# The next pair's modulation weights fetched piece by piece on GpSimd

## The chip, the core and the metric

The kernel runs on one NeuronCore of a Trainium2 chip. The metric is the device time of one execution, in microseconds (us). The core has five engines, each with its own instruction stream: TensorE (PE, matmuls and transposes), VectorE (DVE), ScalarE (ACT), GpSimd (POOL) and SyncE (SP, which here only issues DMAs). They meet at semaphores. SyncE's DMAs go into a hardware queue (q1), GpSimd's into a software queue (q0). The same 16 DMA engines serve both. All data are 32-bit floats.

## The reference

Two blocks run one after the other on x (512 tokens of 1024). The first has two layers of latent attention and dilated attention with gates. The second, also of two layers, is modulated: each layer takes six vectors from a condition vector, and a mixer and a mixture of experts use them.

```python
def adaln(cond, mod_w, mod_b):
    m = jax.nn.silu(cond) @ mod_w + mod_b          # mod_w of a layer: 1024 x 6144
    return jnp.split(m, 6, axis=-1)
...
def reference(...):
    x = first_block(x, norm_g, w_in, q_norm_g, kv_norm_g, w_uq, w_ukv, w_out, final_g)
    return second_block(x, c_2, ctx_2, c_ctx_2, mod_w_2, mod_b_2, ...)
# in second_block, for each layer i:
        sh1, sc1, g1, sh2, sc2, g2 = [m[:, None, :] for m in adaln(c, mod_w[i], mod_b[i])]
        # and, in layer 0, for the context tokens:
            csh1, csc1, cg1, csh2, csc2, cg2 = adaln(c_ctx, mod_w[i], mod_b[i])
```

The products with `mod_w` depend on the condition alone, not on x, so the kernel makes them on GpSimd while the other engines run the first block.

## The kernel before

`first_block` builds the instruction streams of the first block, one function per engine, and `program` puts them and those of `second_block` into one block. TensorE's order is written out by hand. `pa_ready` counts its finished projections, and SyncE's loads wait for it: a weight buffer is loaded again when the projection that last read it is done.

The start: SyncE issues x[0] (L267), small constants, the weights `w_cq` of the first projection in two halves (L271, L272), x[1] to x[3] (L274), and then, without waiting, the weights and tables that follow. ScalarE squares a tile of x (L786), VectorE scales it (L975), TensorE transposes it (`turn_h`, L443), and `project_cq` multiplies it with `w_cq` (L456). The second tile's projection stands behind the transposes of the second and the third tile. Ahead of all that TensorE runs 13 matmuls on ones (L430).

GpSimd's stream (L376 to L424): first it waits for `cs_ready`, which ScalarE sends when the silu of the two condition vectors stands in `cs`. Then it goes through 28 pairs of column groups of `mod_w`: 12 pairs for each of two layers with the condition c, and 4 more pairs of layer 0 with the context's condition. A pair has two pieces (b = 0, 1) of 1024 x 256 weights, 1 MB each, which lie in the two places of `wm`. For each piece `multiply` (L390 to L402) waits for the piece (`m_loaded[b]`), multiplies its 8 slices with `cs` (L395, 8 instructions), folds 8 slices to 4, 2 and 1 (L399 and L401, 7 instructions, all 128x256), and the result in `macc` is stored to a scratch tensor in HBM (L411, 128 KB). At the end of a pair GpSimd waits until both stores have landed (`m_stored`, L412). Its last steps in the first block are the fill of `ys`, a 12 MB scratch tensor (L423), and the wait for that.

Who needs it: SyncE waits for all 56 stores (L349), then loads the sums back in five pieces (`sums_in`), with the load of `w_out` and others behind it in its stream. VectorE waits for the same count in `fold_columns`, and for `ys_filled` ahead of the first `summed_columns`. Late in each layer SyncE waits for the last near projection (L340) and then issues `w_gb`, two `w_qk` and one `w_v` at once, 1 MB each (L341, L255, L248).

Of the kernel before, what the change touches and what calls it, by code (L numbers as in the profile page):

```python
# [11 lines left out]
ds = bass.ds  # L12

P = 128
S, D = 512, 1024
NT, KD = S // P, D // P
DEPTH = 2
# [19 lines left out]
MODW = 6 * D  # L37
MCH = 256
MACC = 2 * MODW + 2 * D
# [19 lines left out]
def first_block(nc, d, keep, stack, sems):  # L59
# [8 lines left out]
    def sem(name):  # L68
        return sems.enter_context(nc.semaphore(name))
# [6 lines left out]
    def by(v, *sizes):  # L76
        if len(sizes) == 1:
            return v.rearrange("p (a n) -> p a n", a=sizes[0])
        if len(sizes) == 2:
            return v.rearrange("p (a b n) -> p a b n", a=sizes[0], b=sizes[1])  # L80
        return v.rearrange("p (a b c n) -> p a b c n", a=sizes[0], b=sizes[1], c=sizes[2])
# [53 lines left out]
    wm = by(wm_flat, 2, KD)  # L135
# [35 lines left out]
    m_loaded = [sem(f"m_loaded{b}") for b in range(2)]  # L171
# [66 lines left out]
    def on(name):  # L238
        def keep_it(f):
            engines[name] = f  # L240
            return f
        return keep_it

    if True:
# [137 lines left out]
        @on("gpsimd")  # L382
        def _(pool):


            mod_v = d["mod_w"].rearrange("l (k p) n -> l p k n", p=P)

            def first(ap):
                return ap.rearrange("a p k n -> p (a k) n")

            def multiply(b, row, loaded):
                pool.wait_ge(m_loaded[b], loaded)
                c_all = cs[:, row * KD:(row + 1) * KD].rearrange("p (k o) -> p k o", o=1)
                for k in range(KD):
                    nc.gpsimd.tensor_tensor(wm[:, b, k], wm[:, b, k], c_all[:, k].to_broadcast([P, MCH]), ALU.mult)  # L395
                pool.drain()
                for n in (4, 2):
                    for k in range(n):
                        nc.gpsimd.tensor_tensor(wm[:, b, k], wm[:, b, k], wm[:, b, n + k], ALU.add)  # L399
                    pool.drain()  # L400
                nc.gpsimd.tensor_tensor(macc[:, b], wm[:, b, 0], wm[:, b, 1], ALU.add)  # L401
                pool.drain()  # L402

            def pair(layer, col, out, row, n):

                for b in range(2):
                    pool.dma_start(wm[:, b], first(mod_v[layer, :, :, ds(col + b * MCH, MCH)]))\  # L407
                        .then_inc(m_loaded[b], 16)
                for b in range(2):
                    multiply(b, row, 16 * n + 16)  # L410
                    pool.dma_start(d["macc"][:, ds(out + b * MCH, MCH)], macc[:, b]).then_inc(m_stored, 16)  # L411
                pool.wait_ge(m_stored, 32 * n + 32)  # L412

            pairs = MODW // (2 * MCH)
            pool.wait_ge(cs_ready, 1)
            with pool.Fori(0, DEPTH) as l:
                with pool.Fori(0, pairs) as i:
                    pair(ds(l, 1), i * (2 * MCH), l * MODW + i * (2 * MCH), 0, l * pairs + i)
            with pool.Fori(0, 2 * D // (2 * MCH)) as i:
                pair(slice(0, 1), i * (2 * MCH), 2 * MODW + i * (2 * MCH), 1, DEPTH * pairs + i)  # L420
            pool.wait_ge(const_loaded, 48)
            ys = d["ys"].rearrange("(c p) n -> p c n", p=P)
            pool.dma_start(ys, qtab[:].rearrange("p (o h) n -> p o (h n)", o=1).to_broadcast(list(ys.shape))).then_inc(ys_filled, 16)  # L423
            pool.wait_ge(ys_filled, 16)  # L424
# [2526 lines left out]
```

## Time and profile before

| | us |
|---|---|
| runs of the kernel before, median of 3 | 2024.22 (2020.77 to 2026.27) |
| the profiled execution, its own time | 2023.61 |
| its span in the trace | 2022.0 |
| TensorE busy | 1977.7 (98% of the span) |
| GpSimd busy | 731.3 (36%) |
| VectorE busy | 750.9 (37%) |
| ScalarE busy | 561.8 (28%) |
| moved by the GpSimd queue q0 | 103.82 MB |
| moved by the SyncE queue q1 | 216.98 MB |

All times of rows are counted from the start of the span. The time of an execution is 1.6 us longer than its span. An engine's busy time does not count the issue of DMAs as work on the path of others, and a DMA's time to landing runs from its issue to its semaphore. "Idle before" is the time in which the engine stood still just ahead of an instruction, with what ended it.

### The profile page before, as it was taken

The page shows a single profiled execution, that of the slowest core. Times are in us where ns is not written, and L with a number is a line of the kernel's source. Part 1 is how long each engine was busy: PE and PEld are TensorE (multiplying, and loading weights), DVE is VectorE, ACT ScalarE, POOL GpSimd, SP SyncE. Part 2 cuts the span into 40 slices and gives each one's busy share as a digit, 9 for nine tenths or more (in the row PEclk, how much of TensorE's full clock was granted, in tenths as well). Part 3 has the DMA queues.
Part 4 walks back from the last instruction along what each step waited for, and adds up shares of the span by engine and source line. Part 5 has one row for each costly group of instructions (what it writes and reads, how often), then busy time and mean ns, then how long its engine had stood idle before and what let it go on. Part 6 is the DMA issues. An engine that isn't in the chain of part 4 may idle for free.

```text
span 2022.0 us, 28519 instructions
## 1 busy us (share of the span) xinstructions
PE 1977.7 (98%) x10560; PEld 1193.9 (59%) x10560; DVE 750.9 (37%) x1628; ACT 561.8 (28%) x1227; POOL 731.3 (36%) x1057
## 2 busy tenths in 40 slices
PE   9999999999999999999999999999999899989999
PEld 6544556655455455566554556547887444448886
DVE  1344443343112344433464637435222411444223
ACT  3234342215121443422152216422111311122110
POOL 1757576757575667676400121001100100001001
PEclk9999999999999999999999999998999999999999
DMA  7332434243354434332754220108996621139995
GB/s 289 113 123 81 139 127 154 69 180 120 114 196 146 162 106 138 125 132 90 280 227 167 78 83 1 64 32 321 375 365 231 242 83 42 63 132 359 364 367 209
DMA packets 74035, 338.03 MB, mean 167 GB/s; under 512 B 8712, under 2 KB 11206, under 8 KB 59334
## 3 DMA queue, kind: packets, MB, share of 16 engines
q1 hardware_dynamic: 41688, 216.98, 29.0%
q0 software_dynamic: 27920, 103.82, 14.7%
q10 hardware_dynamic: 4320, 15.73, 1.9%
q8 instruction: 76, 1.25, 0.2%
q14 instruction: 31, 0.25, 0.0%
HBM read 292.47 MB, written 44.04 MB: 166 GB/s over the span
## 4 chain that ended last, share of the span: by engine, by line
PE 91%; DVE 4%; DMA 2%; issue 2%; ACT 1%; DVEq 1%; SPq 0%; POOL 0%; ACTq 0%; POOLq 0%
PE psA L464 25%; PE psA L1844 11%; PE psA L1728 9%; PE psA L456 9%; PE psA L1765 6%; PE psA L627 5%; PE psSO L1874 5%; PE psT L443 3%; PE psA L505 3%; PE psSO L534 3%; PE psSO L544 2%; PE psT L1839 1%; DVE pool_mem L2694 1%; PE psSO L565 1%; PE psSO L600 1%
## 5 line engine op out<-in xcount | busy, mean ns | idle before, releaser
L464 PE MATMUL psA<-gB,pool_mem 128*128 128x512 f32 x1024 | 455.3, 597 | 0.0
L464 PEld LDWEIGHTS psA<-gB,pool_mem 128*128 128x128 f32 x1024 | 189.5, 190 | 224.2 <-issue 224.2
L395 POOL TENSOR_TENSOR pool_mem<-pool_mem,cs 128x256 f32<-128x256 f32 x448 | 271.3, 640 | 126.6 <-DMA pool_mem<-in_mod_w 126.0
L399 POOL TENSOR_TENSOR pool_mem<-pool_mem 128x256 f32<-128x256 f32 x336 | 246.2, 762 | 30.2 <-issue 22.3
L1844 PE MATMUL psA<-pool_mem 128*128 128x128 f32 x1952 | 224.2, 275 | 0.0
L1844 PEld LDWEIGHTS psA<-pool_mem 128*128 128x128 f32 x1952 | 221.6, 192 | 1.9 <-issue 1.9
L1728 PE MATMUL psA<-pool_mem 128*128 128x512 f32 (+1 forms) x528 | 208.8, 554 | 5.8 <-DVE pool_mem L2298 2.3
L456 PE MATMUL psA<-pool_mem,gB 128*128 128x256 f32 (+2 forms) x768 | 189.6, 403 | 1.6 <-ACT gB L797 1.6
L456 PEld LDWEIGHTS psA<-pool_mem,gB 128*128 128x128 f32 x768 | 143.9, 190 | 43.5 <-issue 7.1
L1728 PEld LDWEIGHTS psA<-pool_mem 128*128 128x128 f32 x528 | 99.3, 190 | 109.4 <-issue 99.5
L1679 POOL DMA_INDIRECT pool_mem<-xs_scratch,idx x4 | 3.9, 968 | 361.9 <-DVE idx L2432 361.3
L1874 PE MATMUL psSO<-pool_mem 128*128 128x512 f32 x256 | 115.4, 593 | 1.2 <-DVE pool_mem L2504 1.2
L1765 PE MATMUL psA<-pool_mem 128*128 128x512 f32 x256 | 113.9, 595 | 0.8 <-issue 0.8
L627 PE MATMUL psA<-pool_mem 128*128 128x512 f32 x256 | 111.9, 594 | 0.0
L2163 ACT ACTIVATE pool_mem<-psT,mT,amul 128x128 f32<-128x128 f32 x128 | 48.2, 456 | 211.8 <-DVE pool_mem L2511 98.2
L443 PEld LDWEIGHTS psT<-ident,pool_mem 128*128 128x128 f32 x624 | 73.9, 141 | 55.3 <-issue 44.8
L407 POOL DMA_DIRECT2D pool_mem<-in_mod_w x56 | 50.4, 905 | 129.7 <-issue 122.5
L443 PE MATMUL psT<-ident,pool_mem 128*128 128x128 f32 x624 | 88.5, 274 | 6.1 <-ACT pool_mem L852 2.6
L996 DVE LOAD_MASK_SELECT pool_mem<-psA x48 | 0.7, 14 | 242.2 <-PE psA L464 242.2
L1670 POOL COPY idx<-idx 128x1 int32 x28 | 5.8, 208 | 231.9 <-PE psT L1839 231.9
L2511 DVE TENSOR_TENSOR pool_mem<-psSO,gB 128x512 f32<-128x512 f32 x60 | 39.2, 687 | 131.6 <-DMA ys_scratch<-pool_mem 122.1
L852 ACT ACTIVATE pool_mem<-pool_mem,rl 128x512 f32<-128x512 f32 x128 | 84.7, 710 | 7.7 <-DVE rl L1039 7.6
(329 smaller groups left out, 2435.8 us busy)
## 6 DMA issues: line engine op xcount, KB each, us to landing
pool_mem<-in_w_gu SPq DMA_DIRECT2D x32, 2048.0 KB, 9.8
pool_mem<-in_mod_w POOLq DMA_DIRECT2D x56, 1024.0 KB, 7.9
pool_mem<-in_w_dn SPq DMA_DIRECT2D x32, 1024.0 KB, 13.3
pool_mem<-in_w_qk SPq DMA_DIRECT2D x24, 1024.0 KB, 5.1
ys_scratch<-pool_mem ACTq DMA_DIRECT2D x30, 512.0 KB, 9.7
ys_scratch<-pool_mem POOLq DMA_DIRECT2D x1, 12288.0 KB, 44.5
pool_mem<-in_odd_w_in SPq DMA_DIRECT2D x5, 2048.0 KB, 13.9
pool_mem<-in_w_out SPq DMA_DIRECT2D x4, 2048.0 KB, 8.2
```

Of the source, the lines that this page charges most:

```text
L395: nc.gpsimd.tensor_tensor(wm[:, b, k], wm[:, b, k], c_all[:, k].to_broadcast([P, MCH]), ALU.mult)
L399: nc.gpsimd.tensor_tensor(wm[:, b, k], wm[:, b, k], wm[:, b, n + k], ALU.add)
L443: m = nc.tensor.transpose(psT[:, e % 2, tile(i)], block_in, ident[:])
L456: m = nc.tensor.matmul(psA[:, n % 2, 0:cols], hT[:, k, tile(t)], w[:, k, :], start=(k == 0), stop=(k == KD - 1))
L464: m = nc.tensor.matmul(psA[:, n % 2, :], w(i), src[:, k, :], start=(i == 0), stop=(i == len(ks) - 1))
L505: m = nc.tensor.matmul(psA[32 * t:32 * t + 32, n % 2, 0:2 * P], around(hT_wide[:, k, :])[:, c, t], near_w[:, k, :], start=(k == 0), stop=( ...
L627: m = nc.tensor.matmul(psA[:, half, :], mixT[:, k, tile(t)], width(OUT_SLOT[half], 512)[:, k, :], start=(k == 0), stop=(k == KD - 1))
L852: nc.scalar.activation(prob[:, h, 0:keys], prob[:, h, 0:keys], ACT.Copy, scale=rl[:, h:h + 1]).then_inc(p_normed, 1)
L1728: m = nc.tensor.matmul(psA[:, n % 2, 0:width], lhs, rhs, start=(i == 0), stop=(i == len(pairs) - 1))
L1765: m = nc.tensor.matmul(psA[:, half, :], mixT[:, k, tile(t)], halves[half][0][:, k, :], start=(k == 0), stop=(k == KD - 1))
L1844: m = nc.tensor.matmul(out, gu_w[w][:, k, tile(r)], xgT[:, b, k, :], start=(i == 0), stop=(i == KD - 1))
L1874: m = nc.tensor.matmul(psO[:, half, :], hid[:, b, tile(k)], down_w[w][:, k, half * 512:half * 512 + 512], start=(k == 0), stop=(k == 1))
```

## The change

The fetch of a piece leaves the head of a pair. `fetch(layer, col, b)` issues one piece. The two fetches of the first pair now stand ahead of the wait for `cs_ready`. Inside a pair, as soon as piece b has been multiplied and folded, the same piece of the next pair is fetched into its place, and only then is the sum of b stored. The loop over layers is gone: there are three loops one behind the other (12, 12 and 4 pairs), each one turn shorter, with its last pair written out behind it, whose fetches are those of the next part (none behind the very last).

```diff
-            def pair(layer, col, out, row, n):
-
-                for b in range(2):
-                    pool.dma_start(wm[:, b], first(mod_v[layer, :, :, ds(col + b * MCH, MCH)]))\
-                        .then_inc(m_loaded[b], 16)
+            def fetch(layer, col, b):
+                pool.dma_start(wm[:, b], first(mod_v[layer:layer + 1, :, :, ds(col + b * MCH, MCH)])).then_inc(m_loaded[b], 16)
+
+            def pair(out, row, n, then):
+
                 for b in range(2):
                     multiply(b, row, 16 * n + 16)
+                    if then:
+                        fetch(*then, b)
                     pool.dma_start(d["macc"][:, ds(out + b * MCH, MCH)], macc[:, b]).then_inc(m_stored, 16)
                 pool.wait_ge(m_stored, 32 * n + 32)
 
-            pairs = MODW // (2 * MCH)
+            pairs, step = MODW // (2 * MCH), 2 * MCH
+            parts_of = ((0, 0, pairs, 0), (1, 0, pairs, MODW), (0, 1, 2 * D // step, 2 * MODW))
+            for b in range(2):
+                fetch(0, 0, b)
             pool.wait_ge(cs_ready, 1)
-            with pool.Fori(0, DEPTH) as l:
-                with pool.Fori(0, pairs) as i:
-                    pair(ds(l, 1), i * (2 * MCH), l * MODW + i * (2 * MCH), 0, l * pairs + i)
-            with pool.Fori(0, 2 * D // (2 * MCH)) as i:
-                pair(slice(0, 1), i * (2 * MCH), 2 * MODW + i * (2 * MCH), 1, DEPTH * pairs + i)
+            done = 0
+            for at_part, (layer, row, count, out) in enumerate(parts_of):
+                with pool.Fori(0, count - 1) as i:
+                    pair(out + i * step, row, done + i, (layer, (i + 1) * step))
+                done += count
+                pair(out + (count - 1) * step, row, done - 1, (parts_of[at_part + 1][0], 0) if done < MACC // step else None)
```

GpSimd at the start of the program, before (`in_mod_w` is the modulation weights in HBM, `pool_mem` the memory that holds `wm` and `macc`):

```order
L2917 UNCONDITIONAL_BRANCH [waits barrier_Pool_Activation_PE_DVE_SP_gather]
L416 UNCONDITIONAL_BRANCH [waits cs_ready]
L417 UNCONDITIONAL_BRANCH
L417 ISA
L407 DMA pool_mem<-in_mod_w 128x8x256
L407 ISA
L407 DMA pool_mem<-in_mod_w 128x8x256
```

and now:

```order
L2923 UNCONDITIONAL_BRANCH [waits barrier_Pool_Activation_PE_DVE_SP_gather]
L405 DMA pool_mem<-in_mod_w 128x8x256 x2
L423 UNCONDITIONAL_BRANCH [waits cs_ready]
L423 ISA
L395 ISA
L395 TENSOR_TENSOR pool_mem<-pool_mem,cs 128x256 [waits m_loaded0]
```

The first two fetches have moved from behind the wait for `cs_ready` to ahead of it. GpSimd in one turn of the loop, before, from the multiplication of the second piece to the end of the pair:

```order
L395 TENSOR_TENSOR pool_mem<-pool_mem,cs 128x256 [waits m_loaded1]
L395 TENSOR_TENSOR pool_mem<-pool_mem,cs 128x256 x7
L399 TENSOR_TENSOR pool_mem<-pool_mem 128x256 x6
L401 TENSOR_TENSOR pool_mem<-pool_mem 128x256
L411 ISA
L411 DMA macc_scratch<-pool_mem 128x256
L412 ISA
L417 REGISTER_ALU [waits m_stored]
```

and now:

```order
L395 TENSOR_TENSOR pool_mem<-pool_mem,cs 128x256 [waits m_loaded1]
L395 TENSOR_TENSOR pool_mem<-pool_mem,cs 128x256 x7
L399 TENSOR_TENSOR pool_mem<-pool_mem 128x256 x6
L401 TENSOR_TENSOR pool_mem<-pool_mem 128x256
L405 ISA
L405 DMA pool_mem<-in_mod_w 128x8x256
L413 ISA
L413 DMA macc_scratch<-pool_mem 128x256
L414 ISA
L423 REGISTER_ALU [waits m_stored]
```

A fetch of 1 MB now stands ahead of each store, and the wait for the stores still ends the pair. The other engines' streams are the same.

## Rows read from the trace of the kernel before

**Rows 1.** The page: busy times and the chain that ended last, by engine.

```profile
PE 1977.7 (98%) x10560; PEld 1193.9 (59%) x10560; DVE 750.9 (37%) x1628; ACT 561.8 (28%) x1227; POOL 731.3 (36%) x1057
...
PE 91%; DVE 4%; DMA 2%; issue 2%; ACT 1%; DVEq 1%; SPq 0%; POOL 0%; ACTq 0%; POOLq 0%
```

**Rows 2.** TensorE's largest wait, 40 to 1100 us: total us, times, longest us.

```profile
PE psT L443 <- ACT pool_mem L852: 2.6, 1, 2.6
```

**Rows 3.** GpSimd by line: busy us, mean ns | idle us before, with releasers.

```profile
L395 POOL TENSOR_TENSOR pool_mem<-pool_mem,cs 128x256 f32<-128x256 f32 x448 | 271.3, 640 | 126.6 <-DMA pool_mem<-in_mod_w 126.0
...
L407 POOL DMA_DIRECT2D pool_mem<-in_mod_w x56 | 50.4, 905 | 129.7 <-issue 122.5 <-DMA macc_scratch<-pool_mem 7.2
```

**Rows 4.** GpSimd's timeline: start us, us, instruction [idle before]. First pairs, and the end.

```profile
38.79 2.01 POOL L407 DMA_DIRECT2D pool_mem<-in_mod_w  x2 [38.12 <-issue]
47.59 4.61 POOL L395 TENSOR_TENSOR pool_mem<-pool_mem,cs 128x256 f32<-128x256 f32 x8 [6.79 <-DMA pool_mem<-in_mod_w]
...
74.66 1.80 POOL L407 DMA_DIRECT2D pool_mem<-in_mod_w  x2 [3.11 <-issue]
80.72 4.61 POOL L395 TENSOR_TENSOR pool_mem<-pool_mem,cs 128x256 f32<-128x256 f32 x8 [4.26 <-DMA pool_mem<-in_mod_w]
...
986.33 1.44 POOL L423 DMA_DIRECT2D ys_scratch<-pool_mem  x1 [3.51 <-DMA macc_scratch<-pool_mem]
```

**Rows 5.** The chain in order of time, its first long piece: start us, us.

```profile
3.50 8.59 DMA pool_mem<-in_x
```

**Rows 6.** Timeline of all engines, 0 to 45 us.

```profile
2.62 0.36 SPq L271 DMA_DIRECT2D pool_mem<-in_w_cq  x1
...
3.50 1.43 SPq L274 DMA_DIRECT2D pool_mem<-in_x  x3
...
9.22 4.81 PEld L456 LDWEIGHTS psA<-pool_mem,gB 128*128 128x128 f32 x16 [0.51 <-DMA pool_mem<-in_w_cq]
...
17.75 1.07 PE L443 MATMUL psT<-ident,pool_mem 128*128 128x128 f32 x8 [1.94 <-DVE pool_mem L975]
```

**Rows 7.** GpSimd's queue, 38.5 to 48 us: packets, MB, share of 16 engines.

```profile
q0 software_dynamic: 528, 2.04, 63.0%
```

**Rows 8.** A window: busy by engine, then granted clock, DMA share, GB/s.

```profile
4.00:6.00 2.00, 2.00 (x11) 2.00 (x11) 0.00 (x0) 1.42 (x3) 0.00 (x0) 1.00 0.85 236
```

**Rows 9.** Queues, 954 to 960 us: packets, MB, share of 16 engines.

```profile
q0 software_dynamic: 462, 1.83, 91.5%
q1 hardware_dynamic: 9, 0.04, 1.8%
```

**Rows 10.** DMA, 880 to 1130 us in 40 slices; issues with KB, us to landing.

```profile
GB/s 24 248 87 168 24 1 139 218 3 21 0 41 355 417 241 0 24 298 423 406 421 423 420 383 2 0 142 407 43 220 381 73 0 357 316 0 3 5 334 0
...
ys_scratch<-pool_mem POOLq DMA_DIRECT2D x1, 12288.0 KB, 44.5
...
macc_scratch<-pool_mem POOLq DMA_DIRECT2D x7, 128.0 KB, 2.1
```

**Rows 11.** The same for the load of w_v in the last burst.

```profile
pool_mem<-in_w_v SPq DMA_DIRECT2D x1, 1024.0 KB, 15.6
```

**Rows 12.** SyncE's timeline, first and last load of the burst.

```profile
955.72 0.38 SPq L340 DMA_DIRECT2D pool_mem<-in_w_gb  x1
...
957.12 0.43 SPq L248 DMA_DIRECT2D pool_mem<-in_w_v  x1
```

**Rows 13.** TensorE's timeline, the first use of that w_v.

```profile
974.02 3.62 PE L456 MATMUL psA<-pool_mem,gB 128*128 128x256 f32 x16
```

**Rows 14.** TensorE's timeline near 1380 us and in the other layer.

```profile
1379.75 1.97 PE L1839 MATMUL psT<-ident,pool_mem 128*128 128x128 f32 x8 [2.75 <-DMA pool_mem<-xs_scratch,idx]
1381.51 4.07 PE L1854 MATMUL psA<-pool_mem 128*128 128x128 f32 x16
...
1819.66 2.13 PE L1854 MATMUL psA<-pool_mem 128*128 128x128 f32 x16 [0.20 <-ACT pool_mem L2163]
```

**Rows 15.** A window as in rows 8, with the granted clock.

```profile
1380.00:1385.00 5.00, 5.00 (x23) 4.60 (x23) 2.87 (x12) 1.51 (x4) 1.15 (x2) 0.50 0.23 72
```

## The prediction

> **What bounds the kernel now.** Read the page's busy times and its chain of waits first: TensorE (PE) is busy for 98% of the span and holds 91% of the chain that ended last, while GpSimd (POOL), the only engine that the change edits, does not get one per cent of that chain [rows 1]. Then ask whether TensorE ever waits for what GpSimd makes. In the stretch in which GpSimd works on the modulation weights (38.8 to 986.3 us, first and last row of [rows 4]) the largest wait of TensorE is 2.6 us, for ScalarE [rows 2]. No wait of TensorE for a DMA, or for GpSimd, is listed there. So a faster GpSimd stream shortens nothing by itself. What the change can do to the time, it does through the DMA engines, which carry the weights of both: at the start, where the chain itself is a DMA (x lands at 3.50 + 8.59 = 12.1 us [rows 5]), and at two or three later places where a load lands shortly before its use.
>
> **Part 1, the GpSimd stream itself.** From first fetch to fill of ys the 28 pairs take 986.3 - 38.8 = 947.5 us, 33.8 us each. Of a pair, 126.0/28 = 4.5 us is waiting for the fetched pieces, (129.7 - 38.1)/27 = 3.4 us lies between the last store and the next fetch (the wait on m_stored is most of it), and 2 x 0.905 = 1.8 us is the issue of two fetches [rows 3]. The change takes out the 4.5 us, keeps the 1.8 us, and keeps the wait on m_stored, but now each store is issued right behind a 1 MB fetch in the same queue. That is a price the trace does not show. Below: as now, the store lands 2.1 us after its issue [rows 10] and the gap stays 3.4 us. Above: the store lands only behind the fetch. Two fetches fill 63.0% of 9.5 us of the DMA engines, 6.0 us, so one takes 3.0 us [rows 7]; the first of a pair lands within 80.72 - 74.66 = 6.1 us of its issue with the second beside it [rows 4], so I estimate that a lone fetch lands after 5 us and the store right behind it, 5.5 us after the fetch's issue. That is 4.6 us after its own, and the gap grows by 2.5 us. I take the upper end, since one queue serves both. A pair then takes 33.8 - 4.5 + 2.5 = 31.8 us, bounds 29.3 and 31.8. Over 27 pairs 54 us are gained, up to 122 us. The first pair gains 47.59 - 38.8 = 8.8 us, because its fetches no longer start at cs_ready [rows 4], and the last, without a fetch, some 4 us. GpSimd ends near 986 - 54 - 9 - 4 = 919 us plus whatever the start costs. None of it is on TensorE's path, so its worth is **0 us**. SyncE no longer waits at the end for m_stored ahead of w_out; TensorE has no wait for w_out, so that too is 0. Work on GpSimd gets denser, which could lengthen VectorE's steps; TensorE's largest wait of 2.6 us in that stretch [rows 2] says that VectorE has room. I set it at 0, with plus or minus 1 us kept for the range.
>
> **Part 2, the two fetches at the very start.** Before, they are issued at 38.79 us, into a moment in which TensorE has all its weights [rows 4]. Now they stand ahead of the wait for cs_ready, so GpSimd issues them as soon as the kernel begins. I estimate their issues, 0.9 us each [rows 3], at about 1.7 and 2.6 us: SyncE has made its first five by 2.6. SyncE issues the first half of w_cq at 2.62 and x[1] at 3.50 us [rows 6]. The two fetches are 2 MB, 6.0 us of all DMA engines [rows 7]. They are used only at about 38 us, but the engines are already filled by what TensorE waits for: in 4 to 6 us their share is 0.85, so only 0.3 us of room is there [rows 8], and perhaps as much again before and after. What queues behind is x[1], x[2] and x[3], and in part w_cq. Does it have slack? No. The first projection waits 0.51 us for w_cq, and the transposes at 17.75 us end an idle time of 1.94 us that goes back, over VectorE and ScalarE, to x, which is the head of the chain [rows 5, 6]. After that TensorE is hardly idle any more [rows 2], so it cannot make a delay good: whatever x is late stays until the end. Bounds: 0 us, if the fetches' data come only when x has landed; 6.0 us, if all of both fetches goes ahead of x and no idle time is filled. I take 6.0 - 0.6 = **+5.4 us**, near the upper end, because the fetches are issued ahead of x[1] and 3 us of DMA time each are too long to hide in a chain that has none to spare.
>
> How two queues share is shown by [rows 9]: in 954 to 960 us the GpSimd queue moved 1.83 MB and SyncE's 0.04 MB, though SyncE issued four loads from 955.72 us on [rows 12]. What was issued first is served first. By that, w_cq's first half (issued with the fetches) is hardly late, and x[2] and x[3] carry the whole delay. The Trainium skill, page "DMA: Bandwidth & Descriptors", section on queues, rings and completion order, says that each DMA engine goes round robin between the queues with work, a packet at a time. By that, w_cq's first half would be late too, by up to its own remaining time. The sum for x is the same either way, since x lands after both; only the clock rival below depends on it, and this trace's row speaks for the first reading.
>
> **Part 3, the rest.** Three loops written one behind the other replace the nested one: a few registers and branches on GpSimd, 0 us. GpSimd's later work waits for others for far longer than this.
>
> **The sum.** 2023.6 us (the profiled execution, span 2022.0) + 5.4 + 0 = **2029.0 us**. The median of the runs shown is 2024.2, so profile and median agree to 0.6 us, and the sum is +0.24% on the median. A measurement of this kernel can tell about 0.3% (6.1 us) from no change.
>
> **Rivals.**
> 1. *Forecast*: x late by 3 to 6 us, nothing else: 2026.6 to 2029.6. Chance 0.45.
> 2. *The fetches come too late to hurt* (GpSimd's first DMA starts slowly, or x is ahead by the order of issue): 0 to 2 us, 2024 to 2026. For it: x[0] is issued first, and x[1] only 0.9 us after the second fetch; a slightly later GpSimd stands behind it. Against it: even fetches whose data start at 6 us lie ahead of half of x. Chance 0.18.
> 3. *Slower: TensorE's clock falls at the start.* If w_cq's first half is late too, TensorE has nothing between its warming matmuls and the first projection, 5 us instead of half a one. At 1375 to 1380 us it was idle for 2.75 us, and the granted clock of the next 5 us was 0.50, the lower level of 1.2 GHz. Sixteen matmuls took 4.07 us there and 2.13 us in the other layer [rows 14, 15]. With its neighbours I estimate 3 us for such a fall. Some 2 us of it go into the idle time before 17.75 us, so it adds 1 to 2 us: 2030.0 to 2031. It decides if w_cq lands more than about 3 us late. Round robin is for it, [rows 9] against: chance 0.18.
> 4. *Slower: the fill of ys meets the last burst of loads.* At 955.7 to 957.1 us SyncE issues four loads of 1 MB. The last, w_v, lands 15.6 us later, at 972.7, and TensorE uses it at 974.0: 1.3 us to spare, with a pair's fetches in between [rows 11 to 13]. In the changed kernel ys (12 MB, 44.5 us today with 4 MB of others beside it; about 30 us alone by 12.6 MB at the 420 GB/s of those slices [rows 10]) begins near 919 + 5 = 924 and ends near 954, while the burst moves to 961. If a pair gains less than about 1.6 us instead of my 2.0, the fill starts after 934 and overlaps: at an equal share 4.2 MB take up to 10 us longer, less 3 to 4 us of room without the fetch, so 3 to 6 us of waiting on top: 2032 to 2035. Chance 0.13.
> 5. *Faster*: it would need a wait of TensorE that an earlier GpSimd ends, and none is listed. For one by another way, chance 0.03; for other losses 0.03.
>
> **How the numbers follow.** Likeliest 2029.0. Rival 2 gives the low end: 2024 less 1 us for VectorE and for the scatter of a median, 2023. Rival 4 gives the high end: 2034 leaves out its worst cases. Slower by over 0.3% (above 2030.3): a quarter of the forecast's own cases, as its upper bound lies at the line (0.12), over half of the clock rival (0.11), nearly all of the ys rival (0.12), others (0.03): 0.38. Faster 0.03. Same 0.59.
>
> **What would show it.** In the changed profile: GpSimd's two first fetches at 1 to 3 us; x[1] landing near 17.5 us instead of 12.1, and the transposes of 17.75 us near 23; GpSimd's wait for in_mod_w gone from 126 us to nearly nothing; the gap after the last store of a pair nearly 6 us; fill of ys at 910 to 930 us. The clock rival would show as the first projection's matmuls taking longer than the second's, the ys rival as a wait of TensorE on in_w_v near 979 us. The prediction is wrong if x[1] lands before 14 us, or if TensorE's work after 100 us is shifted by other than what the start shifted it.

## The result, and the profile after

The changed kernel took **2038.21 us** (median of 5 runs, 2035.28 to 2039.62) against 2024.22 us before (5 runs). The ratio is 1.0063, with a 95% interval of 1.0049 to 1.0077: slower, by about 13 us. Forecast were 2029.0 us, with a range up to 2034. The profiled execution took 2035.71 us, its span 2034.1 us.

On the page of the changed kernel TensorE is still busy for 98% of the span, and the chain that ended last now holds 4% of DMA where it held 2% [rows 1]. Two per cent of the span is 40 us, far more than was lost: the chain counts a transfer from its issue to its landing (w_v's 20.8 us below), and not only the part for which somebody waited. Single waits say more.

```profile
PE 1984.0 (98%) x10560; PEld 1196.9 (59%) x10560; DVE 756.8 (37%) x1628; ACT 561.9 (28%) x1227; POOL 728.6 (36%) x1057
...
PE 88%; DVE 4%; DMA 4%; issue 2%; ACT 1%; DVEq 1%; POOL 0%; SPq 0%; POOLq 0%; ACTq 0%
```

**The start.** The long piece at the head of the chain, in order of time, which was 3.50 + 8.59 us in [rows 5]:

```profile
3.50 14.64 DMA pool_mem<-in_x
```

x[1] now lands at 18.14 us instead of 12.09, 6.05 us later. The cause stands in GpSimd's timeline, and what follows from it in TensorE's (start us, us, instruction, idle before it); lines from L423 of before on are six higher now, so L456 of [rows 6] is L462 here:

```profile
1.53 2.01 POOL L405 DMA_DIRECT2D pool_mem<-in_mod_w  x2 [0.85 <-POOLq L2948]
```

```profile
13.85 7.40 PE L462 MATMUL psA<-pool_mem,gB 128*128 128x384 f32 x16 [1.00 <-DMA pool_mem<-in_w_cq]
21.09 1.04 PE L449 MATMUL psT<-ident,pool_mem 128*128 128x128 f32 x8
23.81 1.06 PE L449 MATMUL psT<-ident,pool_mem 128*128 128x128 f32 x8 [1.68 <-DVE pool_mem L981]
```

The transposes that stood at 17.75 us [rows 6] stand at 23.81: 6.06 us later, which is the delay of x. The first projection moved from 9.22 to 13.85 us, since w_cq came 4.6 us late, and it ran at the low clock (0.50 granted, the lower level of 1.2 GHz), but it is done before x allows the next step. A window of it (us busy of PE, PEld, DVE, ACT, POOL; then granted clock, DMA share, GB/s):

```profile
14.00:16.00 2.00, 2.00 (x4) 1.09 (x5) 0.00 (x0) 0.00 (x0) 0.00 (x0) 0.50 1.00 373
```

**The last burst of loads.** The other place is the one of [rows 11 to 13]. GpSimd's timeline at its end, and the same rows of SyncE and TensorE as there, now:

```profile
917.84 5.05 POOL L395 TENSOR_TENSOR pool_mem<-pool_mem,cs 128x256 f32<-128x256 f32 x8 [5.83 <-DMA macc_scratch<-pool_mem]
...
944.17 1.44 POOL L429 DMA_DIRECT2D ys_scratch<-pool_mem  x1 [1.75 <-DMA macc_scratch<-pool_mem]
```

```profile
959.78 0.38 SPq L340 DMA_DIRECT2D pool_mem<-in_w_gb  x1
...
962.86 1.57 SPq L248 DMA_DIRECT2D pool_mem<-in_w_v  x1
```

```profile
983.68 5.47 PE L462 MATMUL psA<-pool_mem,gB 128*128 128x256 f32 x16 [5.43 <-DMA pool_mem<-in_w_v]
```

The fill of ys is issued at 944.17 us, 42 us earlier than before [rows 4], and is still running when SyncE issues its four loads at 959.78 us. DMA issues of that stretch, with KB and us to landing (44.5 and 15.6 before [rows 10, 11]):

```profile
ys_scratch<-pool_mem POOLq DMA_DIRECT2D x1, 12288.0 KB, 50.5
...
pool_mem<-in_w_v SPq DMA_DIRECT2D x1, 1024.0 KB, 20.8
```

Windows of 5 us there (busy of PE, PEld, DVE, ACT, POOL; then granted clock, DMA share, GB/s) show the DMA engines full, TensorE idle for most of one, and then a lower granted clock, 0.67 (a mean of the two levels, 1.2 and 2.4 GHz, over the window), while it works again:

```profile
974.00:979.00 5.00, 4.25 (x10) 1.52 (x8) 1.14 (x4) 0.00 (x0) 0.00 (x0) 1.00 1.02 429
979.00:984.00 5.00, 0.32 (x1) 0.32 (x2) 2.14 (x5) 0.00 (x0) 0.00 (x0) 0.64 1.01 422
984.00:989.00 5.00, 5.00 (x17) 4.03 (x17) 0.00 (x0) 0.00 (x0) 0.00 (x0) 0.67 1.02 428
```

The projection takes 5.47 us instead of 3.62 [rows 13], so the place costs 5.43 + 1.85 = 7.3 us.

**Where the time went, as one table.** Each trace has the same 10560 matmuls in the same order, so the start of a matmul can be set against the start of the same matmul before. The numbers are us later than before (negative is earlier); the head of the table is the time in the kernel before. The other kernels are those of the experiments.

```
at (us, before)     18      50     210     400     480     700     950     985    2015
after             6.05    6.05    3.18    4.05    4.05    4.05    4.05   11.50   12.07
e1                0.15    1.63   -1.23   -1.23   -1.23   -1.23   -1.23    7.19    7.24
e2                6.48    7.95    5.12    5.12    5.12    5.11    5.70    5.71    8.25
e3                0.13    0.13   -2.73   -2.74   -2.73   -2.74   -1.72   -1.72   -0.04
e4                6.34    9.12    6.26    6.26    6.26    6.52    6.55    6.55    7.58
e8                0.78    2.48   -0.39   -0.39   -0.39   -0.13   -0.10   -0.10    0.56
e11               0.32    1.77   -1.09   -1.09   -1.09   -1.09   -1.09   -1.09    3.43
e12               6.61    7.91    5.05    5.05   10.15   14.34   14.34   14.34   18.07
```

The row "after" has two steps up, 6.05 us at the start and 7.45 us at the burst, and one down: between 190 and 210 us 2.86 us come back, in every kernel of the table. There the trace of before has a loss of its own, the wait of 2.65 us in [rows 2], told of in the last section. Behind 985 us every row grows, by 0.05 us (e1) to 4.5 us (e11), also where the kernels' medians are equal. Nothing here explains that part.

**GpSimd by line** shows how the first of these moved the second. Line, count, busy us, mean ns, idle before it:

```profile
L395 POOL TENSOR_TENSOR pool_mem<-pool_mem,cs 128x256 f32<-128x256 f32 x448 | 267.6, 630 | 201.3 <-DMA macc_scratch<-pool_mem 160.3 <-ACT cs L884 40.6
L399 POOL TENSOR_TENSOR pool_mem<-pool_mem 128x256 f32<-128x256 f32 x336 | 247.5, 764 | 50.2 <-issue 42.2
L405 POOL DMA_DIRECT2D pool_mem<-in_mod_w x56 | 52.4, 937 | 39.6 <-issue 38.7 <-POOLq L2948 0.9
```

The wait for in_mod_w, 126.0 us in [rows 3], is gone from the list. The wait for the stores took its place: 160.3 us over 27 pairs, 5.9 us each. A store of 128 KB issued behind a fetch of 1 MB in the same queue lands 5.5 us later, against 2.1 us before [rows 10]:

```profile
macc_scratch<-pool_mem POOLq DMA_DIRECT2D x56, 128.0 KB, 5.5
```

From the first multiplication, 44.10 us, to that of the last pair, 917.84 us, a pair takes 873.7/27 = 32.4 us. Before, from 47.59 us [rows 4] to the row below, it was 911.1/27 = 33.7. GpSimd's timeline, first pair now, then last pair before:

```profile
44.10 4.60 POOL L395 TENSOR_TENSOR pool_mem<-pool_mem,cs 128x256 f32<-128x256 f32 x8 [40.56 <-ACT cs L884]
```

```profile
958.67 4.61 POOL L395 TENSOR_TENSOR pool_mem<-pool_mem,cs 128x256 f32<-128x256 f32 x8 [4.13 <-DMA pool_mem<-in_mod_w]
```

### The profile page after: what moved, and what is told of

It is laid out like the page before. It is cut to its first block, busy times and chain, and to the rows that moved or that the text cites. A ratio compares the mean times of both kernels' runs of the same rounds, so it can differ in the third digit from the quotient of the medians.

```text
span 2034.1 us, 28451 instructions
## 1 busy us (share of the span) xinstructions
PE 1984.0 (98%) x10560; PEld 1196.9 (59%) x10560; DVE 756.8 (37%) x1628; ACT 561.9 (28%) x1227; POOL 728.6 (36%) x1057
## 4 chain that ended last, share of the span: by engine, by line
PE 88%; DVE 4%; DMA 4%; issue 2%; ACT 1%; DVEq 1%; POOL 0%; SPq 0%; POOLq 0%; ACTq 0%
PE psA L470 24%; PE psA L1850 11%; PE psA L1734 9%; PE psA L462 9%; PE psA L1771 5%; PE psA L633 5%; PE psSO L1880 5%; PE psT L449 3%; PE psA L511 3%; PE psSO L540 3%; PE psSO L550 2%; PE psT L1845 1%; DVE pool_mem L2700 1%; DMA pool_mem<-in_w_v 1%; PE psSO L571 1%
## 5 line engine op out<-in xcount | busy, mean ns | idle before, releaser
L395 POOL TENSOR_TENSOR pool_mem<-pool_mem,cs 128x256 f32<-128x256 f32 x448 | 267.6, 630 | 201.3 <-DMA macc_scratch<-pool_mem 160.3
L399 POOL TENSOR_TENSOR pool_mem<-pool_mem 128x256 f32<-128x256 f32 x336 | 247.5, 764 | 50.2 <-issue 42.2
L462 PE MATMUL psA<-pool_mem,gB 128*128 128x256 f32 (+2 forms) x768 | 193.4, 408 | 7.6 <-DMA pool_mem<-in_w_v 5.4
L462 PEld LDWEIGHTS psA<-pool_mem,gB 128*128 128x128 f32 x768 | 146.0, 193 | 51.6 <-issue 8.5
L822 ACT ACTIVATE pool_mem<-psA 128x256 f32<-128x256 f32 x32 | 12.3, 384 | 261.6 <-PE psA L462 261.6
## 6 DMA issues: line engine op xcount, KB each, us to landing
ys_scratch<-pool_mem POOLq DMA_DIRECT2D x1, 12288.0 KB, 50.5
```

The lines of the kernel that those rows point to most:

```text
L462: m = nc.tensor.matmul(psA[:, n % 2, 0:cols], hT[:, k, tile(t)], w[:, k, :], start=(k == 0), stop=(k == KD - 1))
```

## The experiments

All ratios are to the kernel before, run on the same chip beside the others, with a 95% interval; its medians there were 2024.8 to 2025.6 us.

| | edit on the changed kernel | us | ratio |
|---|---|---|---|
| e1 | first fetches late | 2031.38 | 1.0026 (1.0015 to 1.0037) |
| e2 | ys waits for w_v's turn | 2031.04 | 1.0028 (1.0016 to 1.0040) |
| e3 | both | 2024.63 | 0.9995 (0.9983 to 1.0008) |
| e4 | store ahead of fetch | 2032.89 | 1.0037 (1.0023 to 1.0052) |
| e5 | one early fetch, ys waits | 2028.41 | 1.0016 (1.0007 to 1.0026) |
| e6 | fetches after x, ys waits | 2025.56 | 1.0002 (0.9993 to 1.0011) |
| e7 | store first, fetches after x | 2026.28 | 1.0000 (0.9990 to 1.0009) |
| e8 | store first, fetches late | 2025.06 | 1.0001 (0.9992 to 1.0011) |
| e9 | burst spread | 2036.52 | 1.0049 (1.0032 to 1.0066) |
| e10 | more warming matmuls | 2039.18 | 1.0069 (1.0053 to 1.0086) |
| e11 | burst spread, fetches late | 2025.35 | 1.0004 (0.9995 to 1.0013) |
| e12 | as e9 | 2038.32 | 1.0056 (1.0040 to 1.0072) |
| e15 | e9, GpSimd shifted | 2038.89 | 1.0060 (1.0041 to 1.0078) |
| e16 | e9, shifted more | 2037.04 | 1.0050 (1.0030 to 1.0069) |

e13 and e14, earlier forms of the shift, have no time.

The theory after the first trace: two losses that have nothing to do with each other. The early fetches make x late (A), and the fill of ys makes the w_v of the burst late (B). The rivals: that B is a result of A, since A moved TensorE and the burst; that the denser work of GpSimd slows VectorE (C); that the fallen clock at the start costs time of its own (D).

### e1, e2, e3: each loss alone, and neither

e1 puts the first two fetches back where they were, behind the wait for the condition:

```diff
-            for b in range(2):
-                fetch(0, 0, b)
             pool.wait_ge(cs_ready, 1)
+            for b in range(2):
+                fetch(0, 0, b)
```

> Changed kernel, but the first two fetches again stand behind the wait for cs_ready; all else as changed. My theory: the loss has two separate parts, the start (x late by 6.1 us) and the fill of ys meeting the last burst of loads (TensorE waits 5.4 us for w_v and then runs 2 us slower at half clock). This run takes away only the first: x lands at 12.1 us, and ys starts near 948 us, before the burst at 954, so TensorE still waits for w_v, 3 to 10 us, plus about 2 us of low clock. Time 6 to 12 us over before, 2030 to 2036. Rival (the two fetches at the start cause all of it, the rest follows from the shift): no more than 2 us over before. Rival (denser GpSimd work slows VectorE and so TensorE): waits for VectorE spread over the stretch, none for w_v.

e2 leaves the fetches early and holds the fill of ys back until TensorE has done the projection that reads w_v:

```diff
             pool.wait_ge(const_loaded, 48)
+            pool.wait_ge(pa_ready, PA * (DEPTH - 1) + pa_v(3, 0) + 1)
```

> Changed kernel, but GpSimd waits ahead of the fill of ys until TensorE has finished the projection that uses the burst's w_v, so the fill cannot meet the burst. The early fetches stay. My theory: the wait for w_v (5.4 us) and the slow matmuls behind it (2 us) go, x still lands near 18.1 us: time 4 to 7 us over before, 2028 to 2031. Rival (the start causes all of it): still 10 us or more over before. Rival (GpSimd's density): also still over 10 us.

e3 has both edits.

> Both undone: first fetches behind cs_ready, and the fill of ys behind the use of w_v. What is left of the change is the fetch of each later piece as soon as its place is free. My theory: within 3 us of before, 2021 to 2027, because nobody on TensorE's path waits for GpSimd. Rival (GpSimd's density): 5 us or more over before.

Measured were 1.0026, 1.0028 and 0.9995. In e1 x is on time, 3.50 + 8.55 us, and TensorE's timeline has the wait for w_v alone:

```profile
978.60 6.23 PE L462 MATMUL psA<-pool_mem,gB 128*128 128x256 f32 x16 [5.64 <-DMA pool_mem<-in_w_v]
```

In e2 x is as late as in the changed kernel, and the same matmuls, one line further down, wait for nothing. TensorE's and GpSimd's timeline of e2:

```profile
979.73 3.62 PE L463 MATMUL psA<-pool_mem,gB 128*128 128x256 f32 x16
```

```profile
983.97 1.44 POOL L430 DMA_DIRECT2D ys_scratch<-pool_mem  x1 [27.25 <-PE psA L463]
```

Each loss is there without the other: B is no result of A, and the two add within their intervals, 0.26% + 0.28% against 0.63% for both. With neither, the kernel is as fast as before (0.9995, with an interval from 0.9983 to 1.0008), so nothing in the rest of the change costs or gains what can be measured.

### e4: the store ahead of the fetch

```diff
-                    if then:
-                        fetch(*then, b)
                     pool.dma_start(d["macc"][:, ds(out + b * MCH, MCH)], macc[:, b]).then_inc(m_stored, 16)
+                    if then:
+                        fetch(*then, b)
```

> Changed kernel with one pair of lines swapped: the store of a sum is issued ahead of the fetch of the next piece. The early fetches stay and the fill of ys does not wait. My theory: the gap after a pair's last store is 5.9 us because the stores' landing stands behind a 1 MB fetch; with the store first it falls to 2 to 3 us, a pair to about 29 us, and ys starts near 860 us instead of 944, ends before 910, and so misses the burst at 960: no wait for w_v, time 4 to 7 us over before from the start alone. Rival (the gap has another cause, for instance GpSimd's fixed time to take up a semaphore): gap stays 5 to 6 us, ys starts near 940, and the wait for w_v stays.

Measured: 1.0037. The wait for the stores shrinks from 160.3 to 49.5 us, 1.8 us a pair. By line, and the fill of ys in the timeline of e4:

```profile
L395 POOL TENSOR_TENSOR pool_mem<-pool_mem,cs 128x256 f32<-128x256 f32 x448 | 264.0, 622 | 93.6 <-DMA macc_scratch<-pool_mem 49.5 <-ACT cs L884 43.6
```

```profile
851.60 1.44 POOL L429 DMA_DIRECT2D ys_scratch<-pool_mem  x1 [1.74 <-DMA macc_scratch<-pool_mem]
```

The fill is over at 851.6 + 40.4 = 892 us, long before the burst, and there is no wait for w_v. Loss A remains. At 8.0 us the loss is above the 4 to 7 expected; its trace has 2.78 us more behind the start, in which the clock is low (see D, below). So loss B goes away not only by holding the fill back, but as well by having it done early: it is a matter of where the transfer lies. This run also shows the fill with little beside it: 40.4 us, in which the other queue moved 2.10 MB. DMA queues of e4, 851.6 to 892 us (packets, MB, share of 16 engines):

```profile
q0 software_dynamic: 3088, 12.58, 79.8%
q1 hardware_dynamic: 288, 2.10, 12.3%
```

### e5, e6, e7, e8: how many fetches, how early

e5 issues one of the two fetches ahead of the wait for the condition and the other behind it, e6 and e7 wait for x's last tile first. e5 and e6 hold ys back as e2 does, e7 and e8 have the store first as e4, and e8 fetches as late as e1.

e5:

```diff
-            for b in range(2):
-                fetch(0, 0, b)
+            fetch(0, 0, 0)
             pool.wait_ge(cs_ready, 1)
+            fetch(0, 0, 1)
```

e6 and e7:

```diff
+            pool.wait_ge(x_loaded[NT - 1], 16)
             for b in range(2):
                 fetch(0, 0, b)
             pool.wait_ge(cs_ready, 1)
```

> Half the dose at the start: only the first piece is fetched ahead of the wait for cs_ready, the second behind it. The fill of ys waits as in the run with that edit, so the burst is out of it. My theory: x is late by the DMA time of what is fetched ahead of it, 3 us for 1 MB against 6 us for 2 MB: x[1] lands near 15.1 us, time 2 to 4 us over before, 2027 to 2029. Rival (any GpSimd DMA at the start costs a fixed time): x[1] lands near 18 us, 6 us over before.

> Both first pieces are fetched early, but only once x's last tile has landed (about 14.6 us), so the 2 MB go beside weights that TensorE needs later. The fill of ys waits. My theory: x lands at 12.1 us as before, w_ckv and the others become some 6 us later but are used from 36 us on, no new wait: within 3 us of before, 2021 to 2027. Rival (2 MB more at the start cost TensorE wherever they are put): a new wait of TensorE for w_ckv or another load of the start, 3 us or more over before.

> A version meant to keep the early fetches without either loss: first fetches once x has landed, each store ahead of the next fetch, no wait ahead of the fill of ys. My theory: x at 12.1 us, ys from about 845 us and over before the burst at 954: within 3 us of before. It does not beat before, since TensorE never waits for GpSimd. Rival (an earlier GpSimd frees VectorE or the DMA queues for TensorE): faster than before by over 3 us.

> As the last, but with the first fetches behind cs_ready, as in the kernel before. My theory: ys starts near 855 us, no wait at the burst, within 3 us of before. Against the last run it tells whether the place of the first fetches matters once x is out of their way: it should not.

With one fetch (e5) x lands at 3.51 + 12.29 = 15.8 us, 3.7 us late, and the ratio is 1.0016: about half the bytes, about half the loss. With both fetches, but only after x (e6, issued at 14.87 us), x lands at 3.51 + 8.50 us and the ratio is 1.0002. The heads of their chains, e5 and e6:

```profile
3.51 12.29 DMA pool_mem<-in_x
...
3.51 8.50 DMA pool_mem<-in_x
```

That settles A: it is the place of the 2 MB in the stream of DMAs. e7, which fetches after x and has the store first, is at 1.0000. e8 tells what the faster GpSimd is worth. In its timeline the fill of ys comes at 844.85 us, 141 us earlier than before [rows 4]:

```profile
844.85 1.44 POOL L429 DMA_DIRECT2D ys_scratch<-pool_mem  x1 [4.04 <-DMA macc_scratch<-pool_mem]
```

and the ratio is 1.0001. None of GpSimd's time for these sums is on the path that ends the kernel.

### e9, e12, e11: the burst spread out

The load of w_gb, with the wait ahead of it, moves behind the two w_qk and the w_v, so that w_v no longer has w_gb ahead of it and is issued about 10 us earlier (e11: at 946.83 us).

```diff
-                    if hp == 2:
-                        sp.wait_ge(pa_ready, base + PA_NEAR_V[1][3] + 1)
-                        sp.dma_start(ring[2][:, 2048:4096].rearrange("p (j n) -> p j n", j=2),
-                                     d["w_gb"][L, 0:2].rearrange("j p n -> p j n")).then_inc(spare_loaded, 16)
...
                     load(0, d["w_v"][L, hp + 1], KD * 256)
+                    if hp == 2:
+                        sp.wait_ge(pa_ready, base + PA_NEAR_V[1][3] + 1)
+                        sp.dma_start(ring[2][:, 2048:4096].rearrange("p (j n) -> p j n", j=2),
+                                     d["w_gb"][L, 0:2].rearrange("j p n -> p j n")).then_inc(spare_loaded, 16)
```

> Changed kernel with SyncE's last burst in each layer taken apart: the wait for the near projection and the load of w_gb behind it now stand after the two loads of w_qk and the load of w_v, whose own buffers are free earlier. The fill of ys is left where it is (944 us). My theory: w_v is issued well before the projection that uses it and lands in time although ys runs beside it, so TensorE's wait of 5.4 us and the 2 us of low clock behind it go, and only the start is left: 4 to 7 us over before. Rival (the fill of ys slows TensorE in itself, not by a late w_v): no change, 10 us or more over before.

> The spread burst with the early fetches once more, in more rounds. Its first profile had no wait for w_v, but two steps of VectorE of 4.7 and 4.4 us (0.9 and 0.8 us as a rule) that TensorE waited for, 3.5 and 1.5 us. My theory: those come and go from run to run and do not belong to the edit, so the ratio comes to 1.002 to 1.0035, the start alone. Rival: it stays near 1.005, and the spread burst brings a loss of its own, which a profile without such steps would show as another wait of TensorE.

> Changed kernel with SyncE's last burst taken apart (w_gb with its wait behind the loads of w_qk and w_v) and the first fetches behind cs_ready again. The fill of ys still runs over that place, from about 950 us. Its partner without the edit of the burst was 1.0026 of before. My theory (the fill costs by the late w_v and the clock behind it, nothing else): no wait for w_v, within 3 us of before, ratio 0.9985 to 1.0015. Rival (the fill costs TensorE its 6 us in another way too, which the run with the spread burst and the early fetches, 1.0049, would show): ratio 1.0025 or more.

e11 came out as expected: fetches late, the fill at 939.35 us running right over the place, no wait for w_v, ratio 1.0004. So, within the measurement, the fill costs only through the late w_v. e9 missed: the wait for w_v was gone too, but the ratio was 1.0049, and not that of loss A alone. e12, the same kernel again, gave 1.0056; the expectation that the rest over loss A would not come again missed. TensorE's largest waits, 60 to 1140 us, of e12 (us in total, times, longest):

```profile
PE psSO L571 <- DVE pool_mem L1011: 3.5, 1, 3.5
PE psT L449 <- ACT pool_mem L858: 2.3, 1, 2.3
PE psSO L540 <- DVE pool_mem L1033: 1.8, 2, 0.9
```

and its timeline of all engines at the first of them:

```profile
471.63 0.57 POOL L413 DMA_DIRECT2D macc_scratch<-pool_mem  x1
472.05 4.75 DVE L1009 TENSOR_TENSOR pool_mem<-pool_mem,ropeD 128x512 f32<-128x512 f32 x1
472.22 5.04 POOL L395 TENSOR_TENSOR pool_mem<-pool_mem,cs 128x256 f32<-128x256 f32 x8
...
477.87 1.22 PE L571 MATMUL psSO<-pool_mem 64*128 64x128 f32 x8 [3.53 <-DVE pool_mem L1011]
```

A step of VectorE that takes 0.69 us elsewhere takes 4.75 us, for as long as GpSimd's eight multiplications run, and TensorE waits for its result. Behind it the granted clock is 0.68, in a window of e12 with the columns of above:

```profile
478.00:483.00 5.00, 5.00 (x69) 4.15 (x69) 1.40 (x4) 1.63 (x4) 4.60 (x7) 0.68 0.01 3
```

Together the table has +5.10 us here, and +4.19 us between 480 and 700 us, at the wait of 2.3 us. This is rival C, in a kernel in which B is gone. In e11 the same step, at 465.91 us, took 0.69 us and stood 0.45 us ahead of GpSimd's multiplications.

By the times, not every execution has this loss. The six runs of e12 took 2041.65 (the traced one), 2040.59, 2040.38, 2036.26, 2031.88 and 2031.20 us. The last two are about what loss A alone gives (e2: 2031.04).

### e15, e16: the meeting of GpSimd and VectorE moved

I had taken these long steps for an accident of where the two streams meet. If so, a GpSimd that begins some us later misses the place. e15 and e16 are e9 with 6 (e15) and 12 (e16) fillings of a buffer on GpSimd behind the wait for the condition, whose values are overwritten later. The edit of e15:

```diff
             pool.wait_ge(cs_ready, 1)
+            for _ in range(6):
+                nc.gpsimd.memset(macc[:, 0], 0.0)
+                pool.drain()
```

> Spread burst with early fetches, and 6 more memsets of 128x256 on GpSimd, each with a drain, behind the wait for cs_ready. They move its whole stream later by a few us and change nothing else. My theory: the loss of that kernel over the start (1.0056 against the 1.0028 of the start alone) is two VectorE steps, at 472 and 568 us, that begin just before GpSimd starts 8 multiplications in a row and end with them. With the stream moved, these two steps take 0.7 us again, and the ratio comes to 1.002 to 1.004, unless the shift brings another such meeting on TensorE's path. Rival (the spread burst itself loses 5 us): ratio stays at 1.005 or more with the step at 472 us short.

> The same with 12 memsets, a second distance. My theory: the steps of VectorE at 472 and 568 us short, ratio 1.002 to 1.004 unless another meeting lies on TensorE's path. Rival: ratio 1.005 or more whatever the distance.

Ratios of 1.0060 and 1.0050, and the same step was long again. The timeline of e15, in which the line is three further down:

```profile
476.97 0.57 POOL L413 DMA_DIRECT2D macc_scratch<-pool_mem  x1
477.38 4.76 DVE L1012 TENSOR_TENSOR pool_mem<-pool_mem,ropeD 128x512 f32<-128x512 f32 x1
477.56 5.05 POOL L395 TENSOR_TENSOR pool_mem<-pool_mem,cs 128x256 f32<-128x256 f32 x8
```

The expectation that the step becomes short fell. In e12, e15 and e16 it begins 0.42, 0.41 and 0.42 us after the store's issue, although GpSimd's first multiplication was 3.8 (e15) and 5.2 us (e16) later than in e12. But the edit did not move GpSimd alone. Between 50 and 190 us of the table's head TensorE lost 4.2 us in e15 and 2.4 us in e16, and VectorE's step came 5.3 and 2.3 us later than in e12, as did GpSimd's multiplications beside it. So the meeting was not moved away, and the theory that it is an accident of where the streams meet was not tested. With the same 0.41 to 0.42 us in all three it looks as if the two streams pull each other back into step, but no run shows by what. What is shown: the loss at this place stands in all four traces with both edits (spread burst and early fetches), each the slowest run of its kernel, and neither in e11 (spread burst alone) nor in the changed kernel, e2 and e4 (early fetches alone). Whether it takes both, or came by chance with them, is open.

### e10: more warming matmuls at the start

To test D, more matmuls whose results nobody reads were put ahead of the first projection:

```diff
-            unread(2)
+            unread(11)
...
-            unread(13)
+            unread(26)
```

> Changed kernel with more of the matmuls on ones at the start: 26 instead of 13 ahead of the first transposes and 11 instead of 2 ahead of the first projection, to fill the idle time in which the granted clock fell to 0.50. My theory: the first projection runs at full clock, 5.4 instead of 7.4 us, and it gains nothing, since the transposes at 23.8 us wait for x all the same: within 2 us of the changed kernel, 10 us or more over before. Rival (the fallen clock is part of the loss at the start): 2 us faster than the changed kernel or more, with x landing at the same time.

It overshot. The first projection began only at 19.19 us, and the transposes that stand at 23.81 us in the changed kernel at 26.28, so the ratio of 1.0069 says nothing of the clock. Other runs do say something on D. At 18 us the table has the delay of x, at 50 us that and the clock: the changed kernel adds 0.00 us in between, e2 1.47, e12 1.30 and e4 2.78, but e1 adds 1.48, e8 1.70 and e11 1.45 as well, without early fetches. The granted clock was 0.66 in e2 and 0.51 in e4 from 23 to 28 us, and 0.68 in e1 from 18 to 23 us, where before has 1.00. A clock that is lower for a while at the start comes with or without the change. Whether the untraced runs of the changed kernel have such a piece is not shown.

## Why the prediction was wrong

The time, 2038.2 us, lies 9 us above the 2029.0 forecast, and 4 us above the range. By its steps:

- **What bounds the kernel: right.** GpSimd is not on the path: e8 has it done 141 us earlier for a ratio of 1.0001.
- **Part 2, the early fetches: right in mechanism, nearly so in size.** Forecast +5.4 us, bounds 0 and 6.0; x came 6.05 us late, just above the upper bound, and e2, with this loss alone, lies 0.28% (5.7 us) above before. That the two are so near is in part luck: e2's trace has 1.47 us of low clock on top, and gets back 2.86 us that only before loses. TensorE made nothing of the delay itself good. The bound was too low because it took the part of 2 MB that the engines carry in 6.0 us [rows 7]; that x would be late by all of it was the safer reading.
- **How two queues share: wrong, without effect on the term of the start.** I read [rows 9] as "issued first is served first". With both queues loaded they share evenly. DMA queues of the changed kernel, 4 to 13.8 us (packets, MB, share of 16 engines):

```profile
q0 software_dynamic: 392, 1.54, 48.4%
q1 hardware_dynamic: 501, 1.60, 44.2%
```

and at the burst, 965 to 970 us:

```profile
q0 software_dynamic: 252, 1.03, 52.4%
q1 hardware_dynamic: 248, 1.00, 48.6%
```

So w_cq came 4.6 us late, and w_v, issued 19 us behind the fill, was late but landed at 962.86 + 20.8 = 983.7 us, 11 us before the fill did (944.17 + 50.5 = 994.7). By the Trainium skill, page "DMA: Bandwidth & Descriptors", section on queues, rings and completion order, each DMA engine goes round robin between the queues with work, a packet at a time. The second pair of rows agrees, with 252 packets to 248; in the first, GpSimd's queue had no work at the beginning. [Rows 9] show the first few us after SyncE's issue, in which its loads had hardly begun: 0.04 MB of its queue in the 4.3 us from 955.72 to 960 us. Why they began so late is open.
- **Part 1, the stream of GpSimd: the step that failed.** Its mechanism held: the wait for the fetches is gone, and the gap behind the last store is 5.9 us, as forecast. Two of its terms were mis-sized. A pair gained 1.4 us (33.7 to 32.4), not 2.0: the idle time ahead of L399 rose from 30.2 to 50.2 us, 0.7 us a pair, which I had not looked at. Over 27 pairs that is 37 us where 54 were forecast. And the last pair, from its first multiplication to the fill, takes 26.3 us against 27.7 before: 1.3 us gained, not 4. The fill of ys so came at 944 us and not at 924.
- **Part 1, how long the fill takes: failed as well.** I took 30 us, from the bytes over the rate of the fullest slices. The quotient left out the loads that cross it. e4 had 40.4 us for the same fill with 2.1 MB beside it, and the changed kernel 50.5 us. By an estimate from e4's figure, even a fill begun at 924 us would have run until 964 and lain over the first part of the burst. The duration that the trace has, 44.5 us with 4 MB beside it, was the better start.
- **Rival 4, the fill meets the burst: this was the case, at a chance of 0.13.** Its condition was put rightly (a gain below 1.6 us a pair, a fill after 934 us), and was met: 1.4, and 944.17 us. It came on top of the loss at the start. The wait it named, on w_v, was found at 983.7 us. It priced 3 to 6 us of waiting and measured are 5.43; it left out the lower clock that follows such a wait, 1.85 us more, though [rows 14, 15] had shown the pattern. With it the sum is 5.4 + 7.3 above before, or 2036.3 us, 0.1% below the median measured. That is nearer than it deserves, as it has neither the 2.86 us that came back nor the 1.4 us behind them.
- **Rival 3, the clock falls at the start: it fell, and cost nothing.** The first projection took 7.40 us instead of 5.40, in the shadow of the wait for x. In other kernels' traces the fall comes later and costs 1.3 to 2.8 us, but as often without the early fetches.
- **"Denser work on GpSimd, 0 us, plus or minus 1": right for this kernel, not as a rule.** Up to the burst there are no waits of the changed kernel's TensorE behind VectorE that before did not have, apart from one of 0.9 us between 260 and 300 us; in e12 two such places cost 9.3 us.

The difference of the profiled executions is accounted for: 6.05 - 2.86 + 0.87 + 7.45 + 0.57 = 12.1 us. The medians differ by 14.0 us; the two more are not explained, and are no more than the spread of the runs (2035.28 to 2039.62).

No version beat the kernel before. e3, e6, e7, e8 and e11 equal it within the measurement.

## What to carry to other kernels

A prefetch takes no time from the engine it serves, but its bytes lie in front of someone else's: put it behind the loads for which the first chain waits (here a wait for x's last tile took a loss of 0.28% away). When a background stream is made faster, ask where its last big transfer will land, and take that transfer's duration from the trace: the fill of ys had done no harm at 986 us and does none at 850, but does at 944 (and in e1 at 952). And in one queue, issue the small store that is waited for ahead of the large fetch that is not.

## What the runs showed of the hardware that was not expected

**Long steps of VectorE.** A step of VectorE with two inputs from on-chip memory that starts at about the same time as GpSimd's eight multiplications in a row can last until they are over, or nearly. The kernel before has one, which made the wait of [rows 2]. Its timeline:

```profile
195.47 5.20 DVE L1005 TENSOR_TENSOR pool_mem<-pool_mem 128x512 f32<-128x512 f32 x1
195.53 4.59 POOL L395 TENSOR_TENSOR pool_mem<-pool_mem,cs 128x256 f32<-128x256 f32 x8
```

As a rule such a step takes 0.69 to 0.95 us. The changed kernel has one of 4.57 us at 275.53 us. Such a step costs TensorE nothing to 5 us, by what hangs on it. The Trainium skill, page "GPSIMD Engine Reference", section "Specifications", says that GpSimd's interfaces to on-chip memory are shared with VectorE, with contention where a VectorE instruction has two inputs there or runs in a 2-port perf mode. The rows agree for the steps with two inputs, and give the size: a step that is caught takes five to seven times as long. Steps with one such tensor input are caught too, as in e12 (which mode they ran in, no trace says):

```profile
567.64 4.73 DVE L981 TENSOR_SCALAR pool_mem<-pool_mem,rstd 128x1024 f32<-128x1024 f32 x1
```

Not every step that starts so is caught. In e9 one took 0.69 us, with GpSimd's multiplications 0.07 us behind it, as they began after a wait:

```profile
363.48 0.69 DVE L1009 TENSOR_TENSOR pool_mem<-pool_mem,ropeD 128x512 f32<-128x512 f32 x1
...
363.55 2.68 POOL L395 TENSOR_TENSOR pool_mem<-pool_mem,cs 128x256 f32<-128x256 f32 x3 [5.35 <-DMA macc_scratch<-pool_mem]
```

All 16 traces up to 1000 us have the same pattern. Of the steps with two on-chip inputs that start with the eight multiplications or up to 0.2 us ahead of them, all 19 are caught (over 1.5 us long) where these belong to a pair's second piece, which GpSimd starts without a wait, and none of 11 where they belong to the first piece, which it starts after a wait. Of those that start later, in the first 3 us of the eight, 28 of 69 are caught at a second piece and none of 176 at a first piece, six of these without a wait ahead. What makes the difference, the wait or the piece, no run shows.

**A store behind a fetch.** The same 128 KB store lands in 2.1 us without a fetch just ahead of it (before, e4) and in 5.5 us behind 1 MB in the same queue.

**A wait costs its length and then some.** The wait of 5.43 us for w_v cost 7.3, the one of 3.53 us in e12 5.1; both times the granted clock was 0.67 to 0.68 in the 5 us behind it.
